# The low halves of the first two layers' weight units on GpSimd instead of VectorE, from the seventh unit on

## The edit

The low halves of units 6 to 83 are made by GpSimd. `on_pool` says which units are GpSimd's; the counters that SyncE and TensorE wait for, and VectorE's own `ahead`, follow from it. GpSimd gets a loop over these units (`stretch`) in front of the MLPs that it already serves, and the offset of its counter in the MLPs (`less`) is now counted from `on_pool`. `POOL_MATRICES` names no matrix of the second block. The arithmetic stays the same.

```diff
--- before.py
+++ after.py
@@ -42,6 +42,8 @@
 FF_CHUNKS = 8
 GATE_ORDER = (0, 2, 1, 3)
 TWO_PI = 2.0 * np.pi
+POOL_MATRICES = ("w_in_a", "w_out_a", "w_mem_kv", "w_in_b", "w_out_b")
+POOL_FROM = 6
 RSQRT_MAGIC = float(0x5F3759DF)
 HALLEY = math.sqrt(0.375)
 
@@ -891,7 +893,8 @@
 
         block = ctx.enter_context(nc.Block())
 
-        on_pool = [u[0] == "mlp1" or u[0] == "mlp2" and u[2:] != (1, FF_CHUNKS - 1) for u in units]
+        on_pool = [m >= POOL_FROM and isinstance(u[0], tuple) and u[0][0] in POOL_MATRICES or
+                   u[0] == "mlp1" or u[0] == "mlp2" and u[2:] != (1, FF_CHUNKS - 1) for m, u in enumerate(units)]
         lo_nth = [sum(x == on_pool[m] for x in on_pool[:m]) + 1 for m in range(NU)]
 
         def wait_lo(engine, n):
@@ -998,7 +1001,15 @@
                 pool.tensor_tensor(wlo[:, slot, :], raw[:, slot, :], whi[:, slot, :],
                                    ALU.subtract).then_inc(lo_pool, 1)
 
+            def stretch(begin, end):
+
+                for m in range(begin, end):
+                    if on_pool[m]:
+                        lo(m, m % RING)
+
+            done = 0
             for first, normed in ((f["n"], f["src_n"]) for kind, f in steps if kind == "mlp"):
+                stretch(done, first)
                 for s in range(RING):
                     if s == 2:
                         pool.wait_ge(tsrc, normed)
@@ -1006,8 +1017,10 @@
                 with pool.Fori(1, FF_CHUNKS - 1) as i:
                     for s in range(RING):
                         lo(i * RING + (first + s), (first + s) % RING)
+                done = first + 4 * FF_CHUNKS
                 for s in range(4 * FF_CHUNKS - RING, 4 * FF_CHUNKS - 1):
                     lo(first + s, (first + s) % RING)
+            stretch(done, NU)
 
 
         @block.tensor
@@ -1386,7 +1399,7 @@
                         mm.then_inc(p_done[b], 1)
                 elif kind == "mlp":
                     n0, g0, q0, i0 = f["n"], f["g"], f["q"], 2 * (FF_CHUNKS - 1) * f["i"]
-                    less = n0 - (4 * FF_CHUNKS - 1) * f["i"] - 1
+                    less = n0 - sum(on_pool[:n0]) - 1
 
                     def mlp1(n, slot, g):
                         for u in range(2):
```

## What the kernel has to compute

```python
def first_block(x, mem, ...):
    for l in range(DEPTH):                       # DEPTH = 2
        h = rms_norm(x, norm_gain[l])
        if l % 2 == 0:
            cols = h @ w_in_a[j]                 # 1024 x 11264
            mix = dilated_mixer(...)
            w_out = w_out_a[j]
        else:
            cols = h @ w_in_b[j]                 # 1024 x 5120
            mix = hgrn2_mixer(...)
            w_out = w_out_b[j]
        mem_out = memory_cross_attention(q_mem, mem, mem_norm_gain[l], w_mem_kv[l], ...)
        y = jnp.concatenate([mix, mem_out], axis=-1) * jax.nn.silu(gate)
        x = x + y @ w_out
    return x

def second_block(x, p, ...):
    for i in range(DEPTH_2):                     # DEPTH_2 = 4
        h = gla_mixer / mla_mixer / conv_mixer
        x = layer_norm(ALPHA * x + h, ...)
        x = layer_norm(ALPHA * x + sq_relu_mlp(x, mlp_w1[i], mlp_w2[i]), ...)
        x = x + jax.nn.sigmoid(x @ ple_w_gate[i]) * (p[i] @ ple_w_proj[i])
    return x
```

## Baseline

| | before |
|---|---|
| median of 3 runs | 1888.64 us (1884.83 to 1889.47) |
| profiled execution | 1887.82 us, span 1886.0 us, granted clock 0.996 |
| TensorE (PE) busy | 1850.3 us, 98% |
| VectorE (DVE) busy | 1145.3 us, 61%; 379.6 us of it 167 low halves |
| ScalarE (ACT) busy | 934.6 us, 50%; 550.6 us of it 291 high halves |
| GpSimd (POOL) busy | 577.6 us, 31%; 577.4 us of it 124 low halves |
| DMA | 325.02 MB, mean 172 GB/s |

### Profiler output for the unedited kernel

One profiled execution on the slowest core, in us unless ns is written; L12 is line 12 of the kernel. 1 busy time (PEld: TensorE's weight loads), 2 busy tenths in 40 slices (PEclk: granted clock), 3 DMA queues, 4 the chain that ended last, 5 costly groups with the idle time before them and its releaser, 6 DMA issues.

```text
span 1886.0 us, 25520 instructions
## 1 busy us (share of the span) xinstructions
PE 1850.3 (98%) x10144; PEld 1600.0 (85%) x10144; DVE 1145.3 (61%) x2026; ACT 934.6 (50%) x1092; POOL 577.6 (31%) x128
## 2 busy tenths in 40 slices
PE   7999999999999999999999999999999999999998
PEld 5888888888898988888888888899888889888887
DVE  5788878877888788222776422576622287862227
ACT  5655555445654554444554544453444455544443
POOL 0000000000000002888201788400588800058880
PEclk9999999999999999999999999999999999999999
DMA  8344444554243334655443555454655543365551
GB/s 311 137 158 155 146 163 155 185 195 149 97 157 118 133 134 184 223 178 194 178 178 134 192 189 200 179 200 155 233 198 185 197 179 134 107 234 201 188 194 65
DMA packets 53562, 325.02 MB, mean 172 GB/s; under 512 B 8625, under 2 KB 12081, under 8 KB 16209
## 3 DMA queue, kind: packets, MB, share of 16 engines
q1 hardware_dynamic: 45200, 309.97, 45.4%
q10 hardware_dynamic: 8256, 13.58, 2.2%
HBM read 322.48 MB, written 1.05 MB: 172 GB/s over the span
## 4 chain that ended last, share of the span: by engine, by line
PE 86%; DVE 9%; issue 2%; ACT 1%; SPq 1%; DMA 0%; DVEq 0%; ACTq 0%
PE project L1032 32%; PE output L1032 30%; PE turn L1404 5%; PE project L1404 5%; PE project L1410 2%; PE turn L1410 2%; PE turn L1232 2%; DVE wlo L1846 2%; PE output L1195 1%; PE output L1172 1%; DVE arena L2187 1%; SPq L961 1%; DVE arena L1964 1%; DVE arena L2210 1%; PE turn L1151 1%
## 5 line engine op out<-in xcount | busy, mean ns | idle before, releaser
L998 POOL TENSOR_TENSOR wlo<-raw,whi 128x2048 fp32r<-128x2048 f32 x124 | 577.4, 4689 | 1259.8 <-ACT whi L1473 1243.1
L1473 ACT ACTIVATE whi<-raw 128x2048 fp32r<-128x2048 f32 x291 | 550.6, 1910 | 327.6 <-PE project L1404 166.1
L1032 PE MATMUL project<-whi,XT 128*128 128x512 f32 x1376 | 450.9, 398 | 1.9 <-DVE arena L1997 0.9
L1846 DVE TENSOR_TENSOR wlo<-raw,whi 128x2048 fp32r<-128x2048 f32 x167 | 379.6, 2285 | 21.9 <-ACT whi L1473 21.6
L1032 PEld LDWEIGHTS project<-whi,XT 128*128 128x128 f32 x1376 | 258.5, 188 | 56.1 <-DVE wlo L1846 1.9
L1032 PE MATMUL output<-whi,YTh 128*128 128x512 f32 x736 | 288.8, 392 | 1.5 <-DVE YTl L2339 1.5
L1032 PE MATMUL output<-whi,YTl 128*128 128x512 f32 x736 | 287.3, 390 | 0.0
L1032 PE MATMUL output<-wlo,YTh 128*128 128x512 f32 x736 | 287.0, 390 | 0.0
L2623 DVE TENSOR_TENSOR arena<-project,arena 128x256 f32<-128x256 f32 x48 | 20.4, 425 | 409.0 <-ACT arena L1802 409.0
L1032 PE MATMUL project<-wlo,XT 128*128 128x512 f32 x688 | 268.0, 390 | 0.0
L1032 PE MATMUL project<-XT,whi 128*128 128x256 f32 x1184 | 219.0, 285 | 0.0
(11 more groups left out here) (270 smaller groups left out, 2394.1 us busy)
## 6 DMA issues: line engine op xcount, KB each, us to landing
raw<-in_units SPq DMA_DIRECT2D x291, 1024.0 KB, 4.8
arena<-in_ln_g ACTq DMA_DIRECT2D x8, 512.0 KB, 5.3
arena<-in_ln_b ACTq DMA_DIRECT2D x8, 512.0 KB, 6.8
tok<-in_mem SPq DMA_DIRECT2D x2, 512.0 KB, 6.1
arena<-in_mem_norm_gain ACTq DMA_DIRECT2D x2, 512.0 KB, 5.1
xres<-in_x SPq DMA_DIRECT2D x1, 1024.0 KB, 13.2
arena<-in_mem ACTq DMA_DIRECT2D x1, 1024.0 KB, 6.5
arena<-in_p ACTq DMA_DIRECT2D x4, 256.0 KB, 3.4
```

Of the source, the lines that this page charges most:

```text
L998: pool.tensor_tensor(wlo[:, slot, :], raw[:, slot, :], whi[:, slot, :], ALU.subtract).then_inc(lo_pool, 1)
L1032: mm = pe.matmul(out, x if x_stationary else w, w if x_stationary else x, start=start and i == 0, stop=stop and i == 2, skip_group_check=True)
L1473: act.activation(whi[:, slot, :], raw[:, slot, :], ACT.Copy).then_inc(hi_done, 1)
L1846: dve.tensor_tensor(wlo[:, slot, :], raw[:, slot, :], whi[:, slot, :], ALU.subtract).then_inc(lo_dve, 1)
```

## Forecast, written ahead of the run

The prediction took TensorE to bound the kernel where the change acts. It summed +11 us in the levels, +3 us of new waits elsewhere and about 5 us given back to +9 us, forecasting 1897.5 us, range 1883 to 1920.

## Measured

New time over old: 1.1059, so slower.

The changed kernel takes 2086.31 us (2084.39 to 2087.78), the kernel before, run beside it, 1885.56 us (1884.83 to 1889.47): a ratio of 1.1059, 95% interval [1.1047, 1.1071], 200.8 us slower.

The account below looks back on a forecast made before the run.

Parts of the forecast that it names:

- The bound: Between 40 and 760 us TensorE is busy 708 of 720 us, so relieving VectorE gives back at most about 12 us.
- The mechanism and the direction: A VectorE operation with two SBUF operands waits out GpSimd's, one reading PSUM doesn't; slower by over 0.3% had chance 0.55.
- The loss set against the gain: Units 6 to 83: VectorE's 2.2 us per low half weighed against waits up to 4.6 us; +11 us levels, +3 us elsewhere.
- the 69 low halves outside the levels: Outside 480 to 620 us, VectorE loses on average about what it gains; +3 us of new waits.
- the nine in the levels: At 480 to 620 us, nine times 2.4 us is 22 us, half met by TensorE's slack: +11 us.
- Its bound for one wait: In the levels' chain, a low half on GpSimd takes up to 4.6 us, where it took 2.2.
- The place of the loss: Mostly the second layer's levels, 480 to 620 us, +11 us; the other 69 units +3 us.
- took off 5 us: Over the change's units, the VectorE waits that go were to give back about 5 us.
- The opposite side: GpSimd falls beside PSUM reads or idle VectorE, half of 12 us idle returns: 1882 us; faster by over 0.3%, chance 0.18.

## Afterwards

### Why the prediction was wrong

The main cause of the measured outcome: while GpSimd subtracts, reading SBUF, most of VectorE's operations with SBUF operands wait until that GpSimd operation has ended, and in a row of short operations each one can wait anew. VectorE's work other than low halves grew from 765.7 to 1027.3 us, TensorE's idle time from 35.7 to 183.5 us. With GpSimd filling the same low halves with zeros, reading nothing, the kernel took 1880.7 us beside 1886.3 us before and 2086.3 us with the change. With three fills one after another, 5.5 us for a low half where the subtraction takes 4.6, it took 1900.2 us, so lateness of the low halves isn't the cause.

Point by point:

- **The bound.** The prediction said that TensorE bounds these stages and that relief of VectorE can give back 12 us at most. That holds: with GpSimd filling with zeros, which relieves VectorE nearly without charge, the kernel gained 5.6 us.
- **The mechanism and the direction.** It read from the first MLP that an operation with two SBUF operands waits out GpSimd's and one that reads PSUM doesn't, and held slower for the likeliest. Both were right. In the changed kernel the 128x8 operations went from 0.17 to 4.6 us at the longest, and 1.1 to 1.8 us on average on three of their lines; the copies of 128x384 from PSUM stayed at 0.55 us. The Trainium skill, page SBUF — State Buffer, section "SBUF: two separate sides", calls the port pair that the two engines share an exclusive lock: the one that starts first has it for its whole instruction. It counts VectorE operations with two SBUF inputs only against a GpSimd operation that reads SBUF. The runs agree: no wait of these for a fill (0.17 us), up to 4.6 us for a subtraction.
- **The loss set against the gain, the step that failed.** For the 69 low halves outside the levels (the stage of the second layer from 480 to 620 us) it weighed busy time against busy time: VectorE gets rid of 2.2 us for each and loses about as much by waiting, so +3 us in all. For the nine in the levels it took the difference, 4.6 less 2.2 us, and let TensorE's slack meet half: +11 us. Its bound for one wait, 4.6 us, was right. But VectorE's other work grew by 3.4 us for each low half given away, against 2.3 us gained, and the loss lay where TensorE waits. From 124.67 us on three 128x8 operations in a row took 4.53, 4.48 and 4.42 us: a run of three low halves cost 13.4 us in a chain that took 0.5 us. Before, the low halves stood behind such a chain and cost it nothing (two from 63.45 us on, behind the scalings), so the difference there is the whole run and not 2.4 us for each. The one operation in the first MLP that it went by couldn't show a second wait: it took 3.14 us and waited for the last operation of GpSimd's run, so nothing followed that could block its successors.
- **The place of the loss.** It put +11 us in the levels of the second layer, +3 us in the other 69 units, and took off 5 us, which made +9 us (1888.6 and 9 are 1897.6; it wrote 1897.5) where 200.8 us were measured. With only the second layer's 30 units on GpSimd the kernel took 1949.5 us, +63 us; the 48 units of the attention stage, all of them among the 69, make the other 137 us. The attention stage holds the normalisations: nine dependent operations of 128x8 and eight scalings for each, 17 operations that can each meet one of GpSimd's, and TensorE waits at the end (55.5 us in six waits for one line).
- **Load against place.** That busy times don't decide it is shown by the kernel in which GpSimd is held back to the points of VectorE's program where VectorE made the low halves before: the same subtractions cost 48.3 us there instead of 200.8. VectorE was even busy 33.3 us less than before (1112.0 against 1145.3 us), and the kernel was still slower. VectorE's stretched time, without its signals, was 139.9 us instead of 261.6: it fell to 53%, and the loss of time to 24%. Not all of the 48.3 us is VectorE's waiting: TensorE waits there for low halves that now come late, 8.2 us in all.
- **The clock.** It was left out of the sum. TensorE's busy time grew by 48.8 us at the same number of matmuls: from 60 to 80 us it was busy 6.39 of 20 us and its granted clock was 0.72, a mean of the levels 1.2 and 2.4 GHz. A quarter of the loss (48.8 of 196.6 us of span) thus came on top of the idle time.

The opposite side that the prediction named, 1882 us because GpSimd's operations fall beside PSUM reads or idle time of VectorE, did not come about. The kernel with zero fills came near that number, 1880.7 us, but for another reason: there GpSimd reads nothing.

### What to carry to other kernels

Before work that reads SBUF goes from VectorE to GpSimd, count how many VectorE operations with SBUF operands stand in each chain that TensorE waits for: while GpSimd has such work queued, the chain advances by about one of them per GpSimd operation (three in 13.4 us here), so the price is up to the whole GpSimd run, and the time that the moved work took on VectorE can't be set against it where that work lay outside the chain. Smaller GpSimd pieces hardly help where the chain has as many operations as there are pieces (2060.9 us with each subtraction in four pieces, 2086.3 us whole). What helps is to release GpSimd at a point behind the chain (1935.4 us), and here the cheapest place remained VectorE itself, at 2.3 us a low half (1885.6 us).

### What the runs showed of the hardware

- A GpSimd operation that only writes doesn't hold up VectorE's two-operand operations, but it does hold up single-operand ones from SBUF: TENSOR_SCALAR of 128x2 went from 0.17 to a mean of 1.0 us and 1.96 us at most under three fills of 1.81 us for each low half. A subtraction holds them up too: a TENSOR_SCALAR of 128x8 on int32 took 4.50 us with GpSimd held back to VectorE's old places. The Trainium skill, page SBUF — State Buffer, section "SBUF: two separate sides", counts VectorE operations in a 2-port perf mode against any GpSimd operation, which would fit; in which mode this one ran no run here shows. Not every VectorE operation that reads SBUF waits: TENSOR_REDUCE of 128x512 took 0.69 us at most beside subtractions, as before, and 1.14 us at most beside the threefold fills.
- VectorE operations that don't depend on one another are caught one by one as well: beside a subtraction in four pieces of about 1.27 us, eight scalings in a row, none of which waits for another, took 10.21 us instead of 2.19.
- GpSimd's subtraction was itself little disturbed: 4.48 to 5.58 us each in the changed kernel's first 960 us, median 4.60, where VectorE's operations of 0.17 us took up to 4.58.
